# Attention scores: one product per head on half of the array's rows, instead of zero-padded pairs

## The edit

For each pair p the two heads become two products: the even head on rows 0 to 63 of keys and queries, the odd head on rows 64 to 127, each of 66 columns. They alternate between the halves. A group now holds the even heads (g = 0) or the odd heads (g = 1), where it held heads 0 to 3 or 4 to 7; `head_at` says where `outputs` finds a head. The zeros of `q_pad` stay in place and are no longer read by the scores. The two waits on `s_attn` of a step become one ahead of both groups, with the value of the stricter one, and the mask products follow after all scores.

```diff
--- before.py
+++ after.py
@@ -368,6 +368,10 @@
 
         def flat(ap):
             return ap.rearrange("p a b -> p (a b)")
+
+        def head_at(h):
+
+            return UH * (h % 2) + h // 2
 
         def uc(g):
             return slice(UC * g, UC * g + UC)
@@ -1309,16 +1313,21 @@
                 if t in MIXED:
                     pe.wait_ge(s_qmix, MIXED.index(t) + 1)
                 q = q_mix[MIXED.index(t)] if t in MIXED else q_pad[:, :, :, runs_of(t)[0], :]
-                for g in range(NU):
-                    if NU * t + g >= 3:
-
-                        pe.wait_ge(s_attn, NU * t + g - 2)
-                    for p in range(2 * g, 2 * g + 2):
-                        mm = t_.matmul(zps(t, g)[:, Q * (p % 2):Q * (p % 2) + Q], keys_of[:, P * p:P * p + P], q[:, :, p, :],
-                                       start=(p % 2 == 0), stop=True, skip_group_check=True)
-                    if t < MASKED_STEPS:
-                        mm = add(zps(t, g).rearrange("p (h t) -> p h t", t=HQ), ident_b[:, :], bc(mask_b[:, t, :], [P, UH, HQ], 1))
-                    mm.then_inc(s_z, 1)
+                if t:
+
+                    pe.wait_ge(s_attn, NU * t + NU - 3)
+                for p in range(PAIRS):
+
+                    for g in range(NU):
+                        rows = slice(HD * g, HD * g + HD)
+                        mm = t_.matmul(zps(t, g)[:, HQ * p:HQ * p + HQ], keys_of[rows, P * p:P * p + P], q[rows, g, p, :],
+                                       start=(p == 0), stop=True, skip_group_check=True)
+                        if p == PAIRS - 1 and t >= MASKED_STEPS:
+                            mm.then_inc(s_z, 1)
+                if t < MASKED_STEPS:
+                    for g in range(NU):
+                        add(zps(t, g).rearrange("p (h t) -> p h t", t=HQ), ident_b[:, :],
+                            bc(mask_b[:, t, :], [P, UH, HQ], 1)).then_inc(s_z, 1)
 
             def exponents(t):
                 for g in range(NU):
@@ -1341,7 +1350,7 @@
                 for h in range(HEADS):
                     p, rows = h // 2, slice(HD * (h % 2), HD * (h % 2) + HD)
                     mm = add(ps[rows, O0 + p // 2, Q * (p % 2) + HQ * a:Q * (p % 2) + HQ * b], v[:, HD * h:HD * h + HD],
-                             attn[:, h, a:b, :].rearrange("p r t -> p (r t)"), first=(t == 0 and p % 2 == 0))
+                             attn[:, head_at(h), a:b, :].rearrange("p r t -> p (r t)"), first=(t == 0 and p % 2 == 0))
                 mm.then_inc(s_av, 1)
 
             def pool_map():
```

## The program it belongs to

```python
def one_block(args):
    q_blk, blk = args
    q_pos = blk * Q_BLOCK + jnp.arange(Q_BLOCK)
    causal = k_pos[None, :] < q_pos[:, None]
    z = jnp.einsum('bhqd,bhkd->bhqk', q_blk, k) * inv_sqrt_d
    log_beta = jax.nn.log_sigmoid(z)
    log_1m = jnp.where(causal, jax.nn.log_sigmoid(-z), 0.0)
    later = lax.cumsum(log_1m, axis=3, reverse=True) - log_1m
    a = jnp.exp(jnp.where(causal, log_beta + later, -jnp.inf))
    return jnp.einsum('bhqk,bhkd->bhqd', a, v)
```

## Where the time went without the edit

| what | value |
|---|---|
| median of 3 runs | 296.8 us |
| profiled execution, its own time | 297.72 us |
| profiled execution, span of the slowest core | 295.9 us (cores: 292.5 to 295.9) |
| granted TensorE clock, cores 0 to 3 / 4 to 7 | 1.000 / 0.995 (median) |
| TensorE busy | 283.4 us, 96% of the span |
| VectorE busy | 227.3 us, 77% |
| ScalarE busy | 150.6 us, 51% |
| DMA queue 1, share of 16 engines' span | 88.0% |

### Profiler output for the unedited kernel

How to read it: one execution, slowest core, us unless ns; L and a number is a source line. 1 busy time by engine, 2 the same in 40 slices (tenths; PEclk the granted TensorE clock), 3 DMA queues, 4 the chain that set the end, 5 groups by cost and what they waited for, 6 DMA issues and landing times.

```text
span 295.9 us, 5296 instructions; the slowest of 8 cores (292.5 to 295.9 us)
## 1 busy us (share of the span) xinstructions
PE 283.4 (96%) x1902; PEld 249.5 (84%) x1902; DVE 227.3 (77%) x472; ACT 150.6 (51%) x349; POOL 2.7 (1%) x8
## 2 busy tenths in 40 slices
PE   6699999997999999999999998999999999999994
PEld 3478888887888877888889998999999999999992
DVE  0589699998776989998798487887687586668474
ACT  4244425675755697846453344645363535445350
POOL 1000000000000000000000000000000000000001
PEclk9989999999999999999999999999999999999999
DMA  7999999999979972989979999999999999999202
GB/s 131 296 328 323 332 327 335 314 319 319 310 234 305 313 289 45 264 272 307 323 256 290 301 333 314 342 337 333 316 317 337 333 326 339 313 310 341 81 0 71
DMA packets 23931, 83.42 MB, mean 282 GB/s; under 512 B 2785, under 2 KB 3809, under 8 KB 23906
## 3 DMA queue, kind: packets, MB, share of 16 engines
q1 hardware_dynamic: 23762, 83.09, 88.0%
q10 hardware_dynamic: 144, 0.01, 0.0%
HBM read 82.56 MB, written 0.52 MB: 281 GB/s over the span
## 4 chain that ended last, share of the span: by engine, by line
PE 77%; DMA 9%; DVE 6%; ACT 3%; issue 2%; SPq 1%; DVEq 0%; ACTq 0%
PE ps L1230 28%; PE ps L1211 11%; PE ps L1477 10%; PE ps L1239 7%; PE ps L1241 7%; PE ps L1240 7%; DMA ring<-w 5%; DMA x_and_key<-xk 4%; PE ps L1317 2%; DVE ring L788 2%; PE ps L1487 1%; PE ps L1300 1%; DVE later L900 1%; PE ps L1223 1%; ACT attn L643 1%
## 5 line engine op out<-in xcount | busy, mean ns | idle before, releaser
L1230 PEld LDWEIGHTS ps<-h,ring 128*128 128x128 f32 x672 | 78.6, 190 | 1.6
L1230 PE MATMUL ps<-h,ring 128*128 128x132 f32 x672 | 78.9, 276 | 0.0
L788 DVE SCALAR_TENSOR_TENSOR ring<-ring,c_row 128x1024 f32<-128x1024 f32 x47 | 56.3, 1217 | 1.2 <-DMA ring<-w 1.2
L741 ACT ACTIVATE cgate<-ps,params 128x128 f32<-128x128 f32 x22 | 10.1, 457 | 51.5 <-PE ps L1230 47.6
L1148 DVE SCALAR_TENSOR_TENSOR cgate<-ps,params,cgate 128x128 f32<-128x128 f32 x44 | 15.4, 350 | 20.6 <-ACT cgate L741 19.8
L1167 DVE TENSOR_TENSOR wd_lo<-ring,wd_hi 128x1024 fp32r<-128x1024 f32 x22 | 27.0, 1225 | 5.2 <-ACT wd_hi L755 5.2
L755 ACT ACTIVATE wd_hi<-ring 128x1024 fp32r<-128x1024 f32 x22 | 23.0, 1046 | 1.0 <-PE ps L1477 1.0
L1477 PE MATMUL ps<-wd_hi,ff_hi 128*128 128x512 f32 x44 | 19.2, 435 | 0.1
L1477 PE MATMUL ps<-wd_hi,ff_lo 128*128 128x512 f32 x44 | 17.4, 394 | 0.0
L1477 PE MATMUL ps<-wd_lo,ff_hi 128*128 128x512 f32 x44 | 17.3, 393 | 0.0
L1148 DVE SCALAR_TENSOR_TENSOR cval<-ps,params,cval 128x128 f32<-128x128 f32 x44 | 15.3, 349 | 2.2 <-ACT cval L741 1.0
(11 more groups left out here) (188 smaller groups left out, 566.5 us busy)
## 6 DMA issues: line engine op xcount, KB each, us to landing
ring<-w SPq DMA_DIRECT2D x124, 512.0 KB, 18.0
ring<-xr SPq DMA_DIRECT2D x5, 512.0 KB, 16.0
w_value<-w SPq DMA_DIRECT2D x4, 512.0 KB, 18.5
x_raw<-xb SPq DMA_DIRECT2D x4, 512.0 KB, 7.2
w_u<-w SPq DMA_DIRECT2D x4, 512.0 KB, 17.4
xj_raw<-xb SPq DMA_DIRECT2D x3, 512.0 KB, 17.8
w_key<-w SPq DMA_DIRECT2D x3, 512.0 KB, 19.1
rows<-xr SPq DMA_DIRECT2D x3, 512.0 KB, 10.0
```

The costliest lines, as they stand in the source:

```text
L741: a_.activation(runs(dst[f % 2][:, :]), own_rows(src), ACT.Identity, scale=c_("conv_w", 2 * 2 * FT + j, 2 * 2 * FT + j + 1), bias=c_("conv ...
L788: v_.scalar_tensor_tensor(out=src, in0=src, scalar=1.0, in1=c_row[:, :], op0=ALU.mult, op1=ALU.mult, accum_out=mod_sum[:, n:n + 1]).then_i ...
L1230: mm = t_.matmul(dst, raw(chunk, k), moving(k), start=(k == 0), stop=(k == KT - 1))
```

## Forecast, written ahead of the run

The prediction took TensorE's own time to bound the kernel through the attention. A gain of 0.6 us in the score products against 0.5 us for order and waits summed to about zero: 296.6 us, between 293.8 and 300.2.

## Timing with the edit

The edit cost 0.7% of the run time.

| | kernel before | changed kernel |
|---|---|---|
| median | 296.54 us (15 runs) | 298.65 us (15 runs) |
| ratio, 95% interval | 1 | 1.007 (1.0053 to 1.0086) |
| span of the slowest core in the profile | 295.9 us | 296.6 us |
| granted TensorE clock of the cores in the profile | 0.991 to 1.000 | 0.997 to 1.000 |
| TensorE busy in it | 283.4 us | 283.4 us |

The changed kernel is slower by 2.1 us.

The account below looks back on a forecast made before the run.

Parts of the forecast that it names:

- What bounds the kernel: Scores, 80 to 160 us: TensorE, busy 79.49 of 80 us, sets the pace; time saved there should reach the end.
- The pace of the new records: Score products: loads of both row halves side by side, 52 ns a record, 0.83 us a step, gaining 0.6 us in all.
- The order and the waits: Each step's scores wait for the previous step's first weights, and the first group's scores complete later: 0.5 us lost.
- The sum: Whole kernel: 0.6 us gained in the scores against 0.5 us for order and waits, about zero, giving 296.6 us.
- The extreme that was named: Score loads of the row halves don't overlap: 1.66 us a step, 6.9 us more, 303.7 us; slower by over 1%: 0.21.

## Looking back

### Why the prediction was wrong

The main cause of the slowdown: a row of score products on half of the rows runs at the same pace as the padded pairs, so it saves nothing, and it costs more TensorE time at its ends, at a place where TensorE is busy almost without a gap. Two half-row records (one for each head of a pair) start every 112 ns, as one padded record did. But the first starts 0.09 us late behind the full product ahead of it, the second pair another 0.05 us late, and where full mask products follow they start 0.10 us late. So an unmasked step grew by 0.14 us and a masked one by 0.24 us. The stretch of the attention grew from 75.2 to 77.0 us on TensorE. With the order and waits of the change but the padded pairs kept it was 75.8 us, so the products carry 1.2 us of these 1.8 and the order and waits 0.6. In the whole time the order and waits alone gave a ratio of 1.0012 (0.9998 to 1.0026) to the kernel before, and the whole change on the same chip 1.0066 (1.0043 to 1.0089). In all 2.1 us were measured (296.54 to 298.65 us, ratio 1.0053 to 1.0086, which is 1.6 to 2.6 us).

**What bounds the kernel: right.** The prediction said that TensorE's own time sets the pace through the attention and that what it gains or loses there reaches the end. From the projections ahead of the first scores to the last step's product with the values the changed kernel needs 77.0 us instead of 75.2, TensorE's part behind that kept its length (139.4 and 139.5 us), and the end is 2.1 us later.

**The pace of the new records: the right idea, a size a little off.** The prediction took two weight loads of 104 ns side by side, 52 ns for a record and 0.83 us for the 16 of a step, a gain of 0.07 us over the 0.90 us of the 8 padded records. The records came every 56 ns on average, which makes 0.90 us for 16: no gain. So the whole forecast gain of 0.6 us in nine steps rested on 4 ns a record that weren't there. The reasoning behind it holds. With half of the columns in each product a pair still started every 112 ns, so the columns are not what sets the pace. With the records of one half one after the other, a record by itself took 112 ns, so the two halves overlap by the full factor of two when records alternate. The trace agrees that half of the rows shorten nothing (a load of 64 rows and 128 columns lasts 188 ns, one of 128 rows 190), and the 112 ns of a record on one half lie close to the page's figure.

**The step that failed: the sum had no term for the ends of a row of half-row products.** From a full product to the first record on half of the rows took 0.32 us, where to the next full product it took 0.23. The padded pairs were full products like those around them. Now each step has this one more change of the array's shape, and a masked step another on the way to its mask products, which are full: they start 0.21 us after the last pair in place of 0.11. Putting the masks ahead of the scores took one change away and shortened such a step from 1.69 to 1.60 us. The way from half of the rows to half of the columns costs the same as the way from full to half of the columns did before (0.21 and 0.20 us), so it adds nothing. To the changes comes the late second pair, 0.16 us after the first in place of 0.11. A sum over the nine steps gives 15 changes of 0.09 to 0.10 us, or 1.4 us, and nine late second pairs of 0.05 us, or 0.45 us. The Trainium skill, "TensorEngine Tiling (Array Packing)", section "Key Properties", says that a change of the tiling mode drains TensorE; these traces agree that such a change costs time, 0.09 to 0.10 us each.

**The order and the waits: right, and of the right size.** The prediction gave 0.5 us. With these alone the stretch of the attention grew from 75.2 to 75.8 us, nearly all of it 0.55 us of idle TensorE at the joint wait of step 1, where half of the scores had been worked off before while ScalarE finished.

**The sum.** The terms were 0.6 us gained and 0.5 us lost, which makes 296.7 us; the forecast said 296.6. The added time per step comes to 1.9 us (three unmasked steps of 0.14, six masked of 0.24) and the wait to 0.6; but in steps 1 and 3 TensorE waits for ScalarE in any case, which swallows part of it, and 1.8 us are left in the stretch. The median lay inside the predicted range, and that is no merit of the sum: its forecast of no change to speak of missed a loss that is clear of the noise, and its gain in the products was a loss. The extreme that was named, no overlap at all with 104 ns a record and 303.7 us, came nearest with the records of one half one after the other: 1.54 us a step in place of 1.66, since part of the row still overlapped, and 1.0166 (1.0043 to 1.0289) of the kernel before.

Not settled: what sets the 112 ns. That it is the load of 128 weight columns is the reading that fits the products with 64-column weights, 16 of which took 0.62 us; a product on half of the rows with fewer weight columns wasn't tried. Nor is it known why the second pair comes late; with 33 columns in place of 66 it was 0.03 us late in place of 0.05.

### What to carry to other kernels

Halving the rows of a product doesn't shorten its weight load, so splitting a zero-padded pair into two products with half of the columns doubles the loads; the halves side by side only make up for that, and with 66 columns the pace was exactly even. Count the changes of the array's shape around such products as well, and put neighbours of one shape together. Read the pace from the middle of a row: a row's time divided by its records mixes in its ends, and 16 records don't make them small. And when groups are interleaved so that they can run side by side, their waits merge into the strictest one: look for a place where the group that was free to start filled a gap.

### What the runs showed of the hardware that was not expected

- Going from full products to products on half of the rows, or back, cost 0.09 to 0.10 us in every step read here in which nothing else was waited for.
- float32 records of 64 rows and 128 weight columns started in pairs every 112 ns when they alternated between the halves and two banks, 56 ns a record, with 66 columns as with 33. Records of one half by themselves started every 112 ns.
- The second pair of such a row started 0.05 us later than the pace with 66 columns.
